# Sixteen gate tiles between the key and value tiles, and one plain row block instead of two, in a hybrid decoder step on eight cores

## The chip, the cores and the metric

One Trainium2 chip; the program runs on all 8 of its cores at once, each with its own share of the work and the same weights. The metric is the device time of the slowest core in microseconds, taken as the median of several runs. Engines are named as in the profile: PE is the matmul engine, DVE the vector engine, ACT the scalar engine, POOL and SP the two others, which here mainly issue transfers.

## What is computed

One layer of a decoder for a prompt of 512 tokens and 8 sample tokens (one per core), model width 1024. All three mixers read the same normalised input, projected by one wide matrix:

```python
xn = rmsnorm(h, norm_g)
parts = jnp.split(xn @ w_in, SPLIT_POINTS, axis=-1)
gates = tuple(jax.nn.sigmoid(parts[9 + i] + b_gate[i]) for i in range(N_BRANCH))
...
y_a = conv_mixer(conv_parts, ...)            # gated causal convolution of width 3
y_b = sb_attention(q, k, v, ...) @ w_br_sb   # stick-breaking attention, 8 heads
y_c = combine_groups(outs, lses) @ w_br_dil  # dilated windows (128,1), (512,4), (2048,16)
...
mixed = gates[0] * y_a + gates[1] * y_b + gates[2] * y_c
h = h + mixed @ w_out
h = h + jnp.square(jax.nn.relu(rmsnorm(h, g) @ w_up)) @ w_down
```

The outputs are the normalised h, the new keys and values, the sliding windows (old rows copied, one new row added) and the convolution's state.

## The kernel before

Each core owns 64 of the prompt's tokens (every eighth) and one sample token; 66 columns (W) with a pad. Keys and values of the stick-breaking attention and of the two finer dilated groups are made for all 512 tokens on every core; everything else for the 66 only.

The weights come as 148 tiles of 0.5 MB (TILES, cut out by `cut`), 128 partitions by 1024 columns, mostly two row blocks of 128 by 512 columns. `sk`, `sv`, `dk` and `dv` with chunk 0 are the key and value tiles for all tokens; `sq`, `dq`, `dk 1`, `dv 1` make the core's own queries, keys and values; `cc`, `ch`, `cb` feed the convolution; `g0`, `g1`, `g2` are the three gates, eight tiles each; `c`, `a`, `b` the three branch matrices; `out`, `up`, `down` the rest. SP loads them in pairs into a ring of 6 pairs (`ring`): load n is issued once pair n-6 is used up.

fp32 precision is made from three matmuls in fp32r: a weight block is split into a high part (ACT, `whi`, 5 buffers, `make_high`) and a low part (DVE, `rlow`, in place in the ring, `make_low`), the activations likewise, and PE does high x high, high x low, low x high. Some row blocks are plain instead: PE multiplies them in fp32 as they come, and ACT and DVE have nothing to do for them. Which ones is said by `WHOLE = (6, 7)` (row blocks 6 and 7 of eight in all tiles of width 1024 but the branches'), by `is_whole`, which adds blocks 2 and 3 of branch `b`, and by `WHOLE_HIDDEN` for `down`.

The order of the work is written out by hand. Every engine runs through the tiles u = 0 to 147: PE multiplies tile u, ACT makes the high part of tile u + 3, DVE empties the bank of a chunk that ended with tile u - 1 and makes the low part of tile u + 3. After tile u each engine does its share of the stages that `STAGES` puts at u (at u + 0.5: inside a key or value tile, after its first row block): `ks` sample keys and values, `sz`, `dz`, `st`, `so`, `do` the stick-breaking attention, `lx`, `ln`, `lt`, `lo` the prompt's dilated attention, `sl`, `sln`, `slt`, `slo` the sample's, `conv` the convolution; a name with `_` is the second half on another engine. `split_sb`, `split_dil` and `split_conv` split the branches' inputs. PSUM banks go round in four rings (`RINGS`): B (4 banks) and R (1) for keys, values and stages, M (2) for the other chunks.

In DRAM to DRAM copies POOL moves the old rows of the windows in 14 pieces (`copy_pieces`), each after a given tile; before that it gathers the sample's pages (`chunk`). Gate tiles 42 to 65 follow the convolution's tiles 30 to 41; the prompt's dilated attention runs as stages between tiles 41 and 58. Each gate chunk is emptied by DVE into `gate_in` with its bias added (`brow`), and ACT takes the tanh right after.

Of the kernel before, what the change touches and what calls it, by code (L numbers as in the profile page):

```python
# [19 lines left out]
P = 128  # L20
# [51 lines left out]
for _kind, _own in (("sv", [("dq", 0, COLS, k) for k in range(0, KC, 2)]),  # L72
                    ("dk", [("dq", 1, REST, 0), ("dq", 1, REST, 4), ("dk", 1, REST, 0), ("dk", 1, REST, 4)]),
                    ("dv", [("dv", 1, REST, 0), ("dv", 1, REST, 4)])):
    for _i, _k in enumerate(range(0, KC, 2)):
        cut(_kind, 0, KC, row_blocks=(_k,))
        if _i < len(_own):
            _own_kind, _chunk, _width, _own_k = _own[_i]
            cut(_own_kind, _chunk, KC, _width, (_own_k,))
for _t in range(4):  # L80
    cut("cc", _t, KC, P)
    cut("ch", _t, KC, P)
for _t in range(4):
    cut("cb", _t, KC, P)
for _b in range(3):
    for _n in range(2):
        cut(f"g{_b}", _n, KC)
# [15 lines left out]
WARM_UP = 17  # L103
SQUARES = 4
# [8 lines left out]
WHOLE = (6, 7)  # L113
# [56 lines left out]
def on_scalar(key):  # L170
# [7 lines left out]
STAGES = [(6, "ks", 0), (7, "ks_", 0), (7, "ok", 0), (13, "ks", 1), (13, "ks_", 1), (21, "ks", 2), (21, "ks_", 2), (25, "ok", 1),  # L178
          (27, "ks", 3), (27, "ks_", 3)]
STAGES += [(STAT_STEP + 0.5, "stat", 0), (8, "tq", 0), (10.5, "dz", 0), (10, "sz", 0), (12.5, "dz", 1), (12, "sz", 1),  # L180
# [5 lines left out]
           (29, "do_", 0), (30, "dred", 0), (31, "dred_", 0)]  # L186
STAGES += [(30, "tdq", 0), (31, "tdq_", 0), (31, "tdq", 1), (32, "tdq_", 1), (32, "tdk", 0), (33, "tdk_", 0), (34, "dvs", 0), (35, "dvs_", 0)]
# [63 lines left out]
def decoder_step(nc, x, o):  # L251
    ctx = ExitStack()
    with ctx:
# [40 lines left out]
        later = place("later", [P, P])  # L294
        selhd = place("selhd", [GH, 2, P])
        maskb = place("maskb", [P, S], BF16)
        sbias = place("sbias", [GH, NG * (P + 1)])
        kwin = place("kwin", [P, NG, 2, P])
        pages = place("pages", [P, PAGES], I32)
        pagef = place("pagef", [P, PAGES])  # L300
# [10 lines left out]
        put("ahead_of_vwin", [P, 3 * D])  # L311
# [222 lines left out]
        def rows_of(e):  # L534

            return slice(HD * e, HD * e + HD)
# [1378 lines left out]
```

## Time and profile before

| | us |
|---|---|
| median of 3 runs | 351.55 |
| lowest and highest run | 351.26, 352.53 |
| profiled execution | 350.68 |
| its span on the slowest core, from the first to the last instruction | 348.9 |
| spans of the 8 cores | 345.8 to 348.9 |
| PE busy | 336.5 (96%) |
| DVE busy | 243.7 (70%) |
| ACT busy | 191.1 (55%) |
| POOL busy | 46.9 (13%) |
| moved by DMA | 98.10 MB, mean 281 GB/s |

Busy time is an average over stages with different limits. A matmul's recorded end is modelled and reaches into the next one, so what a matmul costs is read from the distance of two starts, not from its duration. A fp32 matmul shows as two entries. In a window row the stage's length stands first, then each engine's busy time and instructions in the order PE, PEld (weight loads), DVE, ACT, POOL, the granted TensorE clock (1.00 is full speed), the busy share of the 16 DMA engines and what they moved.

### The profile page before, as it was taken

The numbers are of one execution on the slowest core, as the hardware profiler recorded it, in microseconds if no ns is written. First come the engines' busy times: TensorE is split into PE (matmuls) and PEld (weight loads), VectorE is DVE, ScalarE is ACT, GpSimd is POOL, SyncE is SP. The second block draws the span as 40 slices with busy tenths as digits, with TensorE's granted clock in tenths as the row PEclk, the third lists the DMA queues.
The fourth block names the chain that finished last, engine by engine and source line by source line (L and its number), as shares of the span: only waits on it lengthen the run. The fifth ranks groups of instructions, "written<-read, shape, count | busy, mean of one in ns | idle before, by whom it ended". The sixth has DMA issues, their size and how long they took to land.

```text
span 348.9 us, 4958 instructions; the slowest of 8 cores (345.8 to 348.9 us)
## 1 busy us (share of the span) xinstructions
PE 336.5 (96%) x1877; PEld 239.0 (69%) x1881; DVE 243.7 (70%) x330; ACT 191.1 (55%) x292; POOL 46.9 (13%) x62
## 2 busy tenths in 40 slices
PE   7799999999999999999999999989999999999993
PEld 7677667677989888899855654444545454656992
DVE  0689793458859662576989567897778776968662
ACT  2779543455474452454169555743566647766531
POOL 3007401437310273010000000000000000000000
PEclk9899999999999999999999999999999999999999
DMA  7999896786997579779999889999999999999931
GB/s 199 338 326 319 274 278 228 187 286 174 254 282 253 181 250 300 245 217 251 325 346 319 271 302 320 343 321 326 349 342 334 349 332 348 341 333 341 302 127 31
DMA packets 18365, 98.10 MB, mean 281 GB/s; under 512 B 2955, under 2 KB 3287, under 8 KB 9237
## 3 DMA queue, kind: packets, MB, share of 16 engines
q1 hardware_dynamic: 13973, 83.38, 72.7%
q0 software_dynamic: 3776, 13.89, 13.7%
q10 hardware_dynamic: 592, 0.51, 0.5%
q8 instruction: 15, 0.25, 0.3%
q14 instruction: 9, 0.07, 0.1%
HBM read 96.82 MB, written 6.44 MB: 296 GB/s over the span
## 4 chain that ended last, share of the span: by engine, by line
PE 82%; DVE 9%; issue 3%; ACT 3%; DMA 2%; DVEq 0%; ACTq 0%
PE bankM L1371 49%; PE bankB L1371 25%; DVE rlow L1001 4%; PE bankR L1371 3%; PE bankZ L1371 3%; DMA ring<-in_w_dram 2%; ACT whi L678 1%; PE bankB L1374 1%; PE bankR L1374 1%; DVE mtmp L1004 1%; DVE lg L1004 1%; DVE mix L1001 1%; DVE convt L1001 1%; DVE lstat L1262 1%; DVE convy L1001 0%
## 5 line engine op out<-in xcount | busy, mean ns | idle before, releaser
L1001 DVE TENSOR_TENSOR rlow<-ring,whi 128x1024 fp32r<-128x1024 f32 (+1 forms) x124 | 143.9, 1181 | 41.3 <-ACT whi L678 40.4
L678 ACT ACTIVATE whi<-ring 128x1024 fp32r<-128x1024 f32 (+1 forms) x124 | 122.1, 1018 | 34.4 <-DMA ring<-in_w_dram 23.4
L1371 PE MATMUL bankM<-whi,xm 128*66 128x512 f32 (+1 forms) x132 | 42.2, 383 | 0.0
L1371 PE MATMUL bankM<-whi,hids 128*66 128x256 f32 (+1 forms) x168 | 38.9, 324 | 0.0
L1371 PE MATMUL bankM<-whi,hgs 128*66 128x512 f32 x96 | 35.4, 422 | 0.1
L1371 PE MATMUL bankB<-xsh,whi 128*128 128x512 f32 (+1 forms) x64 | 25.4, 397 | 2.9 <-DVE xsl L1004 2.9
L1371 PE MATMUL bankM<-rlow,hids 128*66 128x256 f32 (+1 forms) x84 | 26.7, 318 | 0.0
L1371 PE MATMUL bankB<-whi,xsh 128*128 128x256 f32 (+1 forms) x72 | 26.3, 365 | 0.0
L1371 PEld LDWEIGHTS bankM<-whi,hids 128*66 128x66 f32 x168 | 21.9, 136 | 5.8 <-issue 0.6
L1371 PEld LDWEIGHTS bankM<-whi,xm 128*66 128x66 f32 x132 | 17.8, 136 | 11.8 <-issue 2.9
L1371 PE MATMUL bankB<-rlow,xsh 128*128 128x256 f32 (+1 forms) x72 | 24.8, 344 | 0.0
L1371 PE MATMUL bankB<-whi,xsl 128*128 128x256 f32 (+1 forms) x72 | 24.7, 344 | 0.0
L618 POOL DMA_INDIRECT kv<-in_kpool_dram,offs x16 | 18.1, 1131 | 46.1 <-DVE offs L1087 22.1
L1371 PE MATMUL bankB<-xsh,rlow 128*128 128x512 f32 (+1 forms) x64 | 24.2, 378 | 0.0
L1371 PE MATMUL bankB<-xsl,whi 128*128 128x512 f32 (+1 forms) x64 | 24.2, 378 | 0.0
L1371 PE MATMUL bankM<-rlow,xm 128*66 128x512 f32 (+1 forms) x66 | 23.8, 361 | 0.0
L1371 PE MATMUL bankM<-xm,whi 128*128 128x396 f32 (+1 forms) x72 | 21.1, 356 | 0.0
L618 POOL DMA_INDIRECT kv<-in_vpool_dram,offs x16 | 18.4, 1148 | 18.8 <-PE bankZ L1371 14.8
L1371 PEld LDWEIGHTS bankM<-whi,hgs 128*66 128x66 f32 x96 | 13.2, 137 | 10.6 <-issue 2.6
L1371 PE MATMUL bankM<-rlow,hgs 128*66 128x512 f32 x48 | 18.9, 393 | 0.0
L1371 PE MATMUL bankM<-ring,xw 128*66 128x512 f32 (+1 forms) x44 | 18.3, 537 | 0.0
L1371 PE MATMUL bankM<-xm,rlow 128*128 128x198 f32 (+1 forms) x72 | 17.6, 250 | 0.0
(267 smaller groups left out, 546.3 us busy)
## 6 DMA issues: line engine op xcount, KB each, us to landing
ring<-in_w_dram SPq DMA_DIRECT2D x71, 1024.0 KB, 7.7
ring<-in_w_dram SPq DMA_DIRECT2D x6, 512.0 KB, 8.9
xr<-in_x_dram SPq DMA_DIRECT2D x8, 257.0 KB, 10.0
out_win_k_dram<-in_win_k_dram POOLq DMA_DIRECT2D x3, 534.0 KB, 6.6
out_win_v_dram<-in_win_v_dram POOLq DMA_DIRECT2D x3, 534.0 KB, 8.1
brow<-in_bgate_dram SPq DMA_DIRECT2D x3, 264.0 KB
bias<-in_bias_dram SPq DMA_DIRECT2D x1, 704.0 KB, 16.5
out_win_k_dram<-in_win_k_dram POOLq DMA_DIRECT2D x1, 445.0 KB, 7.6
```

What stands on the lines that cost most here:

```text
L618: nc.gpsimd.indirect_dma_start(out=kv[:, n % 2, j, :], out_offset=None, in_=x["kpool" if n < 4 else "vpool"], in_offset=bass.IndirectOffse ...
L678: return nc.scalar.activation(out, in_, ACT.Copy, **kw)
L1001: return nc.vector.tensor_tensor(out, a, b, op)
L1004: return nc.vector.scalar_tensor_tensor(out, a, scalar, b, op0, op1)
L1262: nc.vector.tensor_reduce(lstat[:, jp, 0:1], lg[:, jp, :], AX.X, ALU.max, negate=True).then_inc(l_max, 1)
L1371: return nc.tensor.matmul(out, lhsT, rhs, start=start, stop=stop, **kw)
L1374: return nc.tensor.transpose(out, in_, ident[0:rows, 0:rows])
```

## The change

Four parts.

- Tiles: the sixteen tiles of `g0` and `g1` and the tiles of `dq` stand between the key and value tiles, two after each of `sv`, `dk` and `dv`; `dk 1` and `dv 1` follow after them. The convolution's tiles are now 46 to 57, `g2` 58 to 65; from the branches (66) on the order is as before.
- `WHOLE` is `(7,)`: row block 6 is split everywhere outside the branches. `is_whole` makes row blocks 2 and 3 plain in branch `a` too.
- Stages are put to other tiles, spread over the longer key and value part; the dilated attention runs at 49 to 62, and the tanh of the first four gate chunks is a stage of its own at tiles 60 to 63. Gate values live in `gates` and `last_gate`, with the bias loaded there first.
- Transfers: the copies of the windows go to tiles 0, 2, 5, 12, 18, 20, 30, 36 and 54 to 64 (at the last six: four pieces of 534 KB and two of 445 KB); the gates' biases are loaded after load 8, the tokens, the attention's bias and both windows (`kwin`, `vwin`) after load 24, `sbias`, `selhd` and the last gate's bias after load 27.

```diff
-for _kind, _own in (("sv", [("dq", 0, COLS, k) for k in range(0, KC, 2)]),
-                    ("dk", [("dq", 1, REST, 0), ("dq", 1, REST, 4), ("dk", 1, REST, 0), ("dk", 1, REST, 4)]),
-                    ("dv", [("dv", 1, REST, 0), ("dv", 1, REST, 4)])):
+BESIDE = {"sv": (("dq", 0, COLS), ("g0", 0, COLS)), "dk": (("g0", 1, COLS), ("g1", 0, COLS)),
+          "dv": (("g1", 1, COLS), ("dq", 1, REST))}
+for _kind, _chunks in BESIDE.items():
+    _own = [(kind, chunk, width, k) for kind, chunk, width in _chunks for k in range(0, KC, KC * P // width)]
     for _i, _k in enumerate(range(0, KC, 2)):
         cut(_kind, 0, KC, row_blocks=(_k,))
-        if _i < len(_own):
-            _own_kind, _chunk, _width, _own_k = _own[_i]
+        for _own_kind, _chunk, _width, _own_k in _own[2 * _i:2 * _i + 2]:
             cut(_own_kind, _chunk, KC, _width, (_own_k,))
+for _kind in ("dk", "dv"):
+    cut(_kind, 1, KC, REST)
...
-for _b in range(3):
-    for _n in range(2):
-        cut(f"g{_b}", _n, KC)
+for _n in range(2):
+    cut("g2", _n, KC)
...
-WHOLE = (6, 7)
+WHOLE = (7,)
...
-    return kind == "b" and kc in (2, 3) or kind not in ("a", "b", "c") and kc in WHOLE
+    return kind in ("a", "b") and kc in (2, 3) or kind not in ("a", "b", "c") and kc in WHOLE
...
-STAGES += [(41, "lx", 0), (42, "lx_", 0), (43, "lxe", 0), (43, "lx", 1), (44, "lx_", 1), (45, "ln", 0), (45, "lxe", 1), (46, "sl", 0),
-           (47, "ln", 1), (47, "lt", 0), (48, "lt_", 0), (48, "sl_", 0), (49, "sle", 0), (49, "lt", 1), (50, "lt_", 1), (50, "sln", 0),
-           (52, "slt", 0), (52, "lo", 0), (53, "slt_", 0), (53, "lo_", 0), (54, "slo", 0), (55, "slo_", 0), (56, "split_sb", 0),
-           (58, "split_dil", 0)]
+STAGES += [(49, "lx", 0), (50, "lx_", 0), (51, "lxe", 0), (50, "lx", 1), (51, "lx_", 1), (52, "ln", 0), (52, "lxe", 1), (53, "sl", 0),
+           (53, "ln", 1), (53, "lt", 0), (54, "lt_", 0), (54, "sl_", 0), (55, "sle", 0), (55, "lt", 1), (56, "lt_", 1), (56, "sln", 0),
+           (57, "slt", 0), (57, "lo", 0), (58, "slt_", 0), (58, "lo_", 0), (59, "slo", 0), (60, "slo_", 0), (61, "split_sb", 0),
+           (62, "split_dil", 0)]
+STAGES += [(60 + _n, "gate", _n) for _n in range(4)]
...
-                if n == KV_END // 2 + RING + 1:
-                    sp.wait_ge(tile_done, KV_END)
+                if n == GATE_BIAS_AT:
                     for b in range(2):
-                        sp.dma_start(brow[b][:], x["bgate"][b]).then_inc(brow_in[b], 16)
+                        sp.dma_start(gates[:, b, :], x["bgate"][b]).then_inc(gate_bias_in[b], 16)
+                if n == KV_END // 2 + 3:
                     sp.wait_ge(kv_used, 8)
                     sp.dma_start(xtok[:], x["xtok"]).then_inc(xtok_in, 16)
                     sp.dma_start(bias[:].rearrange("p a b -> p (a b)"), x["bias"]).then_inc(bias_in, 16)
+                    sp.dma_start(kwin[:], x["kwin"]).then_inc(kwin_in, 16)
                     sp.dma_start(vwin[:], x["vwin"]).then_inc(vwin_in, 16)
+                if n == KV_END // 2 + RING:
+                    sp.wait_ge(tile_done, KV_END)
+                    sp.dma_start(sbias[:], x["sbias"]).then_inc(sbias_in, 16)
+                    sp.dma_start(selhd[:], x["selhd"]).then_inc(selhd_in, 16)
+                    await_bank(sp, "sz3")
+                    sp.wait_ge(own_k_made, 1)
+                    sp.dma_start(last_gate[:], x["bgate"][2]).then_inc(gate_bias_in[2], 16)
...
-            copy_pieces(11)
+            copy_pieces(12)
             chunk(3)
             chunk(4)
-            copy_pieces(15)
+            copy_pieces(18)
             chunk(5)
-            copy_pieces(17, 19, 21, 23)
+            copy_pieces(20)
             chunk(6)
             chunk(7)
-            copy_pieces(26, 28, 30, 32, 34)
+            copy_pieces(30, 36, 54, 56, 58, 60, 62, 64)
...
-                if (b, n) == (0, 0):
-                    act.wait_ge(v_out, 16)
-                nc.scalar.activation(tg[:, b, COLS * n:COLS * n + COLS], gate_in[:, n, :], ACT.Tanh, scale=0.5).then_inc(gate_made, 1)
+                part = gate_columns(b, slice(COLS * n, COLS * n + COLS))
+                nc.scalar.activation(part, part, ACT.Tanh, scale=0.5).then_inc(gate_made, 1)
...
-                k = 4 - 2 * n
+                k = 4 - n
```

## Rows read from the trace of the kernel before

**Rows 1.** The windows by stage: length, busy us by engine, clock, DMA share, GB/s.
```profile
177.00:188.00 11.00, 10.58 (x60) 5.66 (x58) 9.55 (x15) 8.82 (x15) 0.00 (x0) 1.00 0.99 325
219.00:239.00 20.00, 18.46 (x78) 9.61 (x76) 18.35 (x22) 12.78 (x16) 0.00 (x0) 1.00 1.01 335
253.00:300.00 47.00, 46.88 (x199) 24.79 (x199) 36.38 (x46) 30.17 (x42) 0.00 (x0) 1.00 1.00 340
```

**Rows 2.** PE's waits, 163 to 240 us: line, for whom, total, times, longest.
```profile
PE bankM L1371 <- DVE mtmp L1004: 1.1, 1, 1.1
PE bankM L1371 <- DVE mixs L1004: 0.7, 1, 0.7
PE bankB L1374 <- DVE lg L1267: 0.4, 1, 0.4
PE bankB L1374 <- DVE slog L1004: 0.3, 1, 0.3
```

**Rows 3.** The timeline of PE in the MLP: start us, us, engine, line, operation.
```profile
281.37 0.39 PE L1371 MATMUL bankM<-rlow,hgs 128*66 128x512 f32 x1
...
282.52 1.88 PE L1371 MATMUL bankM<-ring,hg 128*66 128x512 f32 x4
...
284.47 0.40 PE L1371 MATMUL bankM<-rlow,hgs 128*66 128x512 f32 x1
```

**Rows 4.** The timeline of PE at the end of a convolution tile.
```profile
143.08 0.36 PE L1371 MATMUL bankM<-xm,whi 128*128 128x396 f32 x1
...
143.38 0.85 PE L1371 MATMUL bankM<-xw,ring 128*128 128x198 f32 x4
144.07 0.95 PE L1371 MATMUL bankB<-ones,oM 128*128 128x1 f32 x8
```

**Rows 5.** The timeline of PE: starts of two successive cb tiles, and four turns.
```profile
164.69 0.31 PE L1371 MATMUL bankM<-xm,whi 128*128 128x132 f32 x1
...
166.48 0.31 PE L1371 MATMUL bankM<-xm,whi 128*128 128x132 f32 x1
...
187.52 0.60 PE L1374 MATMUL bankB<-ident,lg 128*128 128x128 f32 x4
```

**Rows 6.** The timeline of DVE from the convolution to the sample's shares.
```profile
165.76 0.37 DVE L1310 COPY convu<-cvec 128x4 f32<-128x4 f32 x2
...
168.59 1.22 DVE L1001 TENSOR_TENSOR rlow<-ring,whi 128x1024 fp32r<-128x1024 f32 x1
169.73 0.29 DVE L1147 COPY convt<-bankM 128x132 f32<-128x132 f32 x1
...
170.92 2.35 DVE L1001 TENSOR_TENSOR rlow<-ring,whi 128x1024 fp32r<-128x1024 f32 x2
...
174.38 1.08 DVE L1004 SCALAR_TENSOR_TENSOR lg<-bankB,bias 128x512 f32<-128x512 f32 x2
...
176.29 1.22 DVE L1001 TENSOR_TENSOR rlow<-ring,whi 128x1024 fp32r<-128x1024 f32 x1
...
187.84 0.54 DVE L1004 SCALAR_TENSOR_TENSOR slog<-bankB,sbias 4x387 f32<-4x387 f32 x1
...
190.68 0.14 DVE L1278 RECIPROCAL sstat<-sstat 4x1 f32<-4x1 f32 x1
...
191.48 1.23 DVE L1001 TENSOR_TENSOR rlow<-ring,whi 128x1024 fp32r<-128x1024 f32 x1
```

**Rows 7.** The timeline of ACT: a high half after a wait, and the last.
```profile
175.00 1.06 ACT L678 ACTIVATE whi<-ring 128x1024 fp32r<-128x1024 f32 x1 [7.17 <-DMA ring<-in_w_dram]
...
334.34 1.04 ACT L678 ACTIVATE whi<-ring 128x1024 fp32r<-128x1024 f32 x1
```

**Rows 8.** The timeline of PE: the last, plain tile.
```profile
341.10 1.89 PE L1371 MATMUL bankM<-ring,hidw 128*66 128x256 f32 x8
```

**Rows 9.** The page's queues (packets, MB, share of time) and issues (size, landing).
```profile
q0 software_dynamic: 3776, 13.89, 13.7%
...
out_win_k_dram<-in_win_k_dram POOLq DMA_DIRECT2D x3, 534.0 KB, 6.6
```

More of the change, by code:

```diff
@@ L103 @@
 WARM_UP = 17
+GATE_BIAS_AT = 8
 SQUARES = 4
@@ L293, in decoder_step @@
         ones = place("ones", [P, P])
[L294 to L300, printed above, removed]
+        gates = place("gates", [W, 2, D])
         offs = place("offs", [P, PAGES], I32)
@@ L310, in decoder_step @@
         put = pages_of()
-        put("ahead_of_vwin", [P, 3 * D])
-        vwin = put("vwin", [P, NG, 2 * P])
+        put("ahead_of_kwin", [P, D + 2 * LW])
+        kwin, vwin = put("kwin", [P, NG, 2, P]), put("vwin", [P, NG, 2 * P])
         slots_of = region(2 * KC * S)
@@ L336, in decoder_step @@
         convv = put("convv", [P, 3 * W])
-        brow = [put(f"brow{b}", [W, D]) for b in range(2)]
-        put = slots_of()
-        put("ahead_of_bias2", [P, 10 + 2 * KC, 2, W])
-        brow.append(put("brow2", [W, D]))
+        sbias, selhd = put("sbias", [GH, NG * (P + 1)]), put("selhd", [GH, 2, P])
         stick_of = region(4608)
@@ L345, in decoder_step @@
         xsq, xacc, mask = put("xsq", [P, SQUARES, XW]), put("xacc", [P, OWN + XW]), put("mask", [P, S])
+        pages, pagef = put("pages", [P, PAGES], I32), put("pagef", [P, PAGES])
         put = stick_of()
@@ L350, in decoder_step @@
         slog = put("slog", [GH, NG * (P + 1)])
-        gate_in = put("gate_in", [W, 2, COLS])
         put = stick_of()
@@ L375, in decoder_step @@
         xvar, xscr = put("xvar", [P, NRS - RC]), put("xscr", [P, NRS - RC])
+        later, maskb = put("later", [P, P]), put("maskb", [P, S], BF16)
         put = lg_of()
@@ L413, in decoder_step @@
         x_in = [sem(f"x_in{i}") for i in range(KC)]
-        cvec_in, mask_in, pages_in, small_in, bias_in = (sem(n) for n in ("cvec_in", "mask_in", "pages_in", "small_in", "bias_in"))
+        cvec_in, mask_in, pages_in, later_in, bias_in = (sem(n) for n in ("cvec_in", "mask_in", "pages_in", "later_in", "bias_in"))
         w_last = [sem(f"w_last{i}") for i in range(HALVED)]
@@ L426, in decoder_step @@
         rs_made, gate_made, xtok_in, gfin_in = (sem(n) for n in ("rs_made", "gate_made", "xtok_in", "gfin_in"))
-        brow_in = [sem(f"brow_in{b}") for b in range(3)]
+        gate_bias_in = [sem(f"gate_bias_in{b}") for b in range(3)]
+        sbias_in, selhd_in = sem("sbias_in"), sem("selhd_in")
         xroot_made = sem("xroot_made")
@@ L532, in thrice, with gate_columns @@
             return ap.rearrange("p (r w) -> p r w", r=3)
+        def gate_columns(b, cols):
+            return gates[:, b, cols] if b < 2 else last_gate[:, cols]
         def rows_of(e):
@@ L739, in _ @@
             own_samples()
-            for name, dst in (("later", later), ("selhd", selhd), ("sbias", sbias)):
-                act.dma_start(dst[:], x[name]).then_inc(small_in, 16)
-            act.dma_start(kwin[:], x["kwin"]).then_inc(kwin_in, 16)
+            act.dma_start(later[:], x["later"]).then_inc(later_in, 16)
             def x_root(_):
@@ L908, in mix_high @@
             def mix_high(n):
-                key, k = f"tm{n}", 4 - 2 * n
+                key, k = f"tm{n}", 4 - n
                 src = wide(await_bank(act, key), 4, W)
@@ L976, in _ @@
                     conv_low(kind, n)
-                elif gated[0:1] == "g":
-                    gate(int(gated[1]), gate_chunk)
+                elif gated == "g2":
+                    gate(2, gate_chunk)
                 for stage, n in PLAN_HALF[u] + PLAN[u]:
@@ L1155, in take @@
                     b = int(kind[1])
-                    dve.wait_ge(brow_in[b], 16)
-                    if b:
-                        dve.wait_ge(gate_made, 2 * b + n - 1)
-                    stt(gate_in[:, n, :], await_chunk(dve, chunk)[0:W, :], rs[0:W, RC + 5:RC + 6], brow[b][:, COLS * n:COLS * n + COLS],
-                        ALU.mult, ALU.add).then_inc(taken(chunk), 1)
+                    dve.wait_ge(gate_bias_in[b], 16)
+                    part = gate_columns(b, slice(COLS * n, COLS * n + COLS))
+                    stt(part, await_chunk(dve, chunk)[0:W, :], rs[0:W, RC + 5:RC + 6], part, ALU.mult, ALU.add).then_inc(taken(chunk), 1)
                 elif kind in ("c", "a", "b"):
@@ L1164, in take @@
                     src = await_chunk(dve, chunk)[0:W, :]
-                    gate = tg[:, "abc".index(kind), cols]
+                    gate = gate_columns("abc".index(kind), cols)
                     dst = mix[:, cols] if kind == "c" else mtmp[:]
@@ L1391, in whole @@
                     return hg[:, kc - 4, :]
[L1392 to L1393 removed]
+                if kind in ("a", "b"):
+                    return {"a": convy, "b": osb}[kind][:, kc, :]
                 if kind == "down":
```

34 lines of the change are left out of this document (15 added, 19 removed), and 8 rows, old and new, of the table STAGES.

## The prediction, made before the result was known

> **What bounds the kernel now.** I read the windows by stage first, then PE's waits, then the timelines of PE, DVE and ACT. The windows show TensorE (PE) busy nearly all the time at a granted clock of 1.00, the upper level of 2.4 GHz: 46.88 of 47 us in most of the MLP [rows 1]. Only 10.58 of 11 us and 18.46 of 20 us are busy where the dilated attention and the branches run. The list of waits says who PE waits for there: VectorE (DVE), four times, 1.1 + 0.7 + 0.4 + 0.3 us, and for nobody later [rows 2]. So a microsecond of PE work saved anywhere is worth about one, as long as two neighbours keep up. DVE, which subtracts the high half from every split weight tile, is busy 18.35 of 20 us in the branches but 36.38 of 47 in the MLP. The DMA engines are at a share of 1.00 and 340 GB/s through the MLP [rows 1]. PE must therefore not outrun the loads by much.
>
> **The change, part by part.** The sum is made against the profiled execution, 350.68 us (span 348.9 and 1.78 around it); the median of the runs is 351.55, that is 0.87 more.
>
> Row block 6 becomes split. A split block is three matmuls. In the MLP five of 512 columns start within 281.37 to 282.52, so each takes 0.23 us and a split block 0.69. Two plain blocks run from 282.52 to 284.24 (the next row's 284.47 less one matmul of 0.23): 0.86 each [rows 3]. PE gains 0.17 us a block. 18 blocks of 512 columns change (sq, dq's first chunk, 6 gate chunks, 2 of out, 8 of up): -3.06 us. Three chunks are 256 wide; at half the columns I take half, 0.08 each: -0.24. In a convolution tile a split block takes 0.30 us and the two plain ones 0.69, so 0.05 is gained in each of eight tiles: -0.40 [rows 4]. The cb tiles I take as unchanged. Two blocks of branch a in each of two chunks go the other way, 4 x 0.17 = +0.68. Sum: -3.02 us, of which -1.36 falls in up, -0.34 in out and about -2.0 before the branches.
>
> What pays for it: each newly split half tile costs ACT a copy and DVE a subtraction of half a tile. DVE's subtraction of a whole tile is 1.14 us (168.59 to 169.73) [rows 6], so some 0.6. A chunk of up takes PE 18 x 0.23 + 2 x 0.86 = 5.9 us [rows 3] and some turns, and DVE is free (47 - 36.38) / 47 of it, 1.3 us [rows 1]: hidden. Without that cover it would cost 8 x 0.6 = 4.8 us.
>
> Branch blocks. Two plain tiles of branch a (68 and 73) take two subtractions of 1.14 us out of DVE's queue. The first PE wait, for a bank that DVE empties late (mtmp, 1.1), stood behind such a subtraction and should go. The second (mixs, 0.7) keeps its own queue ahead: one subtraction less (-1.14), the half tile of out added (+0.6), while PE's two plain tiles are 0.34 each longer. I leave 0.7 of the two: -1.07 us, bounds 0 and -1.77 [rows 2].
>
> The gate tiles. Moved, PE's matmuls cost the same: 16 tiles move from a stretch where PE is busy to one where it is busy. Between key and value tiles their ACT copy and DVE subtraction need no cover that is missing: a key or value tile takes PE over 4 us, and DVE's own part there is a few operations. Their tanh is put off to tiles 60 to 63, into ACT's slack (8.82 of 11 us busy at its fullest) [rows 1]. I take 0, with +0.5 as the upper bound. What counts is what no longer lies between: the dilated attention had 24 gate tiles to hide in, and now has the convolution and 8.
>
> Follow DVE from the sample logits (stage sl, tile 53) to the shares that PE turns (slt, tile 57). In DVE's order stand: logits 0.54 (187.84) and a maximum over the same columns, together 1.05, convolution 2.83 (165.76 to 168.59), one subtraction 1.14, emptying of cb 1.19 (169.73 to 170.92), one subtraction 1.14, shares 0.80 (190.68 to 191.48): 8.15 us [rows 6]. PE has four cb tiles of 1.79 (164.69 to 166.48) and two sets of turns at about 0.6: 8.4 us [rows 5]. But DVE comes late. The two logits passes, 1.91 each (174.38 to 176.29), fall into tiles of 2.4 us in which DVE has 1.8 of its own (a subtraction of 7/8 tile, 1.0, and on average 0.8 of the convolution's inputs): 2 x 1.3 = 2.6 behind, 0.6 regained in each of the next two tiles, 1.4 left. So PE waits 1.4 + 8.15 - 8.4 = 1.1 us, where the two waits lg and slog were 0.7: +0.4. Bounds: -0.7 (no lateness) and +3 (none regained and one more subtraction ahead).
>
> SP and POOL. The bias, windows and tokens (1.7 MB) go in one lot after load 24 instead of 22, and before those loads' waits pass anyway (the values' last sum is on PE at tile 37, load 24 needs tile 38). Before, a similar lot delayed a weight tile until ACT had waited 7.17 us for it [rows 7], and PE lost at most the 0.7 of rows 2: the ring absorbs it. On POOL six copies, four of 534 KB and two a sixth smaller (3.1 MB) [rows 9], move to tiles 54 to 64; nothing is queued behind them but the final wait.
>
> DMA is the term that the trace of before doesn't show. From tile 58 to the branches, 8 gate tiles take two chunks of 21 x 0.23 + 0.86 = 5.7 us [rows 3], 11.4 in all, room for 3.9 MB at 340 GB/s [rows 1]. Four copies, two of each size and 2.0 MB in sum, at the software queue's 13.89 MB in 13.7% of 348.9 us = 291 GB/s [rows 9], take room of 2.3; 1.6 MB, 3 tiles, remain against 8 consumed. Against these 5 tiles stand the sample's last sums, which hold PE up meanwhile, and a ring that starts fuller than it used to (slower tiles come before). I put the loads some 2 tiles (1.05 MB, 3.1 us) behind where they were at the branches. At the end of before, the last tile that is split is copied at 334.34, is ready 2.3 us later, and PE starts it 12 matmuls of 0.12 ahead of 341.10, at 339.7: 3 us to spare [rows 7, 8]. The stretch from the branches on gets shorter by 0.4 (0.68 - 1.07) + 0.34 + 1.36 = 2.1. So 3.0 - 2.1 - 3.1 = -2.2 at the old pace of the loads. That was the 82 tiles from the branches on, less some 8 that already lay in the ring, 74 x 0.524 = 38.8 MB, in the 117 us from about 217 to 334: 332 GB/s. At 340, which a full queue holds [rows 1], it takes 2.9 us less and nothing is lost. Bounds 0 and +2.5; I take +0.5, near the row of 340.
>
> The Trainium skill (HBM Reference, Specifications (TRN2)) gives a core about 358 GB/s when both cores of a pair stream. By that figure the loads would have room, the +0.5 would be 0 and the sum 0.5 lower; the rows at 340 with a share of 1.00 speak for a lower ceiling here [rows 1].
>
> Sum: -3.02 - 1.07 + 0.4 + 0.5 = -3.2 us, so 347.5 for the profiled execution and 348.3 for the median.
>
> **The rivals.**
> (a) Loads at the old pace. The tail starves and gives back 2.5 instead of 0.5: 350.3. For it: a DMA share of 1.00, and ACT's 7.17 us when loads once had company [rows 1, 7]. Against it: no PE wait on a load anywhere [rows 2].
> (b) DVE is the bound in the middle: tiles 49 to 60 hold conv, logits and shares without gate tiles between, and PE waits the full +3 instead of +0.4: 350.9. For it: DVE's 18.35 of 20 us under like density [rows 1]; against: that stretch cost PE only 1.8.
> (c) Slower: a copy inside the memory reads and writes there, and counts twice. Then 3.1 MB more is wanted from tile 54 on, 9.1 us at 340 GB/s; the four cb tiles with the attention's sums between them last some 12 us, room for 4.1 MB against 2.1 of weights and 1.2 of copies, so 0.8 MB (2.4 us) of it finds room there. The ring's spare tiles are already spent in the sum, so PE stands 6.7 us: 355.0. It decides as soon as the copies' real pace falls below some 200 GB/s. Against it: the software queue's 291 [rows 9]; but that mixes in gathered pages. 
> (d) All waits and the DMA term vanish: -3.02 - 1.77 - 0.7 = -5.5 at most, -5 with something left: 346.5.
>
> **How the numbers follow.** The forecast, 347 to 349.7: 0.47. (a) 0.17, (b) 0.14, (c) 0.10, (d) 0.12. The range leaves out (c) and the far end of (d): 346.2 to 351.5. About 0.5% (1.76 us) is what a measurement of this kernel can tell from no change; faster by more means below 349.8. The forecast and (d), with a few hundredths of (a) and (b) that fall short of their price, give 0.63; the rest of (a) and (b) 0.27; (c) 0.10.
>
> **What the profile will show.** A chunk of up takes 0.17 us less. In the branches the wait mtmp is gone and mixs is under 1. Around tile 57 PE waits about 1 us for slog or sself. Early stages show PE busy throughout with gate tiles in place. ACT's waits for the ring grow between the gates and the end, without PE following. The forecast is wrong if PE shows waits on loads of over a microsecond, or on DVE in the middle for over 3 us.

## The result, and the profile after

The changed kernel takes 358.96 us in the median (358.13 to 359.28, 4 runs), the kernel before 351.99 on the same chip: ratio 1.0199, interval 1.0171 to 1.0227. It is slower by 7.0 us where 3.2 less were forecast. The profiled execution is one of 358.92 us (span 357.1). Ratios and their intervals, here and below, are formed over the runs in the faster of two states that this program shows, so a ratio can differ by a few tenths of a per cent from the quotient of the medians beside it.

The page of the changed kernel first: the clock in 40 slices of 8.9 us, the chain that ended last, the software queue and the loads with their median time to landing.

```profile
PEclk9899999999999999999999589989999999999998
...
q0 software_dynamic: 3776, 13.89, 14.1%
...
PE 73%; DVE 11%; DMA 10%; issue 3%; ACT 2%; DVEq 0%; ACTq 0%
...
ring<-in_w_dram SPq DMA_DIRECT2D x71, 1024.0 KB, 10.5
```

One slice, from 196 to 205 us, has half of TensorE's clock. A tenth of the chain is waiting for transfers (2% before), and a weight pair needs 10.5 us to land (7.7 before). Where that is shows in the windows by stage on core 7, the slowest (columns as in [rows 1]):

```profile
177.00:188.00 11.00, 11.00 (x82) 10.08 (x81) 10.59 (x21) 5.73 (x11) 0.69 (x1) 1.00 0.53 196
188.00:198.00 10.00, 9.05 (x85) 8.81 (x83) 9.48 (x23) 5.98 (x12) 1.04 (x2) 1.00 0.74 246
198.00:208.00 10.00, 10.00 (x35) 7.68 (x36) 4.26 (x8) 2.50 (x6) 0.00 (x0) 0.50 0.90 234
...
222.00:234.00 12.00, 10.30 (x37) 4.38 (x35) 7.01 (x9) 3.83 (x4) 0.00 (x0) 1.00 1.00 287
234.00:246.00 12.00, 9.60 (x32) 4.34 (x32) 9.86 (x14) 7.95 (x11) 0.00 (x0) 0.86 0.98 324
253.00:300.00 47.00, 46.15 (x210) 25.75 (x208) 40.22 (x53) 34.64 (x52) 0.00 (x0) 1.00 1.00 343
```

Two places are new. From 198 to 208 us TensorE is busy all the time, but at 0.50, its lower level of 1.2 GHz: 10 us in which it does the work of 5. From 222 to 246 it stands 4.1 of 24 us, with the DMA engines full (1.00, 0.98) but moving 287 and 324 GB/s, where they hold 343 in the MLP and held 335 from 219 to 239 us before [rows 1]. TensorE's waits behind 160 us on the same core (columns as in [rows 2]):

```profile
PE bankM L1368 <- DVE mix L1003: 2.1, 1, 2.1
PE bankM L1368 <- DVE mixs L1003: 1.4, 1, 1.4
PE bankM L1368 <- DVE rlow L1000: 1.3, 2, 0.7
PE bankB L1371 <- DVE sself L1277: 0.9, 1, 0.9
PE bankM L1368 <- DVE hgs L1000: 0.9, 1, 0.9
PE bankB L1371 <- DVE mix L1000: 0.8, 1, 0.8
```

All are put down to VectorE, which is not short of time (7.01 of 12 us). It stands in its own order behind a subtraction whose high half ScalarE could not copy yet (3.1 us idle before the one at 232.43); ScalarE's timeline, with the waits for the ring (compare [rows 7]):

```profile
225.66 1.06 ACT L680 ACTIVATE whi<-ring 128x1024 fp32r<-128x1024 f32 x1 [1.93 <-DMA ring<-in_w_dram]
231.34 1.06 ACT L680 ACTIVATE whi<-ring 128x1024 fp32r<-128x1024 f32 x1 [4.63 <-DMA ring<-in_w_dram]
235.12 1.06 ACT L680 ACTIVATE whi<-ring 128x1024 fp32r<-128x1024 f32 x1 [2.73 <-DMA ring<-in_w_dram]
```

So the waits of mix and mixs are late loads passed on. The half clock begins at TensorE's wait for sself. Its timeline there on core 7, and after the line of dots on core 3, which has the same wait and keeps its clock:

```profile
197.97 0.47 PE L1371 MATMUL bankB<-ident,slog 4*128 4x4 f32 x3 [0.95 <-DVE sself L1277]
198.37 2.50 PE L1368 MATMUL bankB<-lT,v 128*128 128x128 f32 x10
...
195.90 0.34 PE L1371 MATMUL bankB<-ident,slog 4*128 4x4 f32 x3 [0.97 <-DVE sself L1277]
196.22 1.35 PE L1368 MATMUL bankB<-lT,v 128*128 128x128 f32 x10
```

The ten sums take 2.50 us on one core and 1.35 on the other. Two of the eight cores (3 and 6) keep the full clock and end at 349.1 and 350.1 us (346.1 and 345.8 before), the others at 351.5 to 357.1.

The work itself did get shorter. Two starts of the plain block in the changed kernel's MLP, one chunk of up apart (compare [rows 3]):

```profile
277.88 1.02 PE L1368 MATMUL bankM<-ring,hg 128*66 128x512 f32 x2
...
283.81 1.02 PE L1368 MATMUL bankM<-ring,hg 128*66 128x512 f32 x2
```

That is 5.93 us a chunk. Before it was 6.14 (282.52, the start of the plain blocks in [rows 3], to 288.66, the next).

### The profile page after: what moved, and what is told of

Read it like the earlier page. It is cut to its first block, busy times and chain, and to the rows that moved or that the text cites. A ratio compares the mean times of both kernels' runs of the same rounds, so it can differ in the third digit from the quotient of the medians.

```text
span 357.1 us, 5045 instructions; the slowest of 8 cores (349.1 to 357.1 us)
## 1 busy us (share of the span) xinstructions
PE 340.1 (95%) x1898; PEld 244.2 (68%) x1898; DVE 255.1 (71%) x347; ACT 201.5 (56%) x308; POOL 50.8 (14%) x62
## 3 DMA queue, kind: packets, MB, share of 16 engines
q1 hardware_dynamic: 14133, 83.78, 72.5%
HBM read 96.82 MB, written 6.44 MB: 289 GB/s over the span
## 4 chain that ended last, share of the span: by engine, by line
PE 73%; DVE 11%; DMA 10%; issue 3%; ACT 2%; DVEq 0%; ACTq 0%
PE bankM L1368 40%; PE bankB L1368 25%; DMA ring<-in_w_dram 10%; DVE rlow L1000 5%; PE bankR L1368 4%; PE bankZ L1368 3%; ACT whi L680 1%; DVE convu L1000 1%; PE bankB L1371 1%; PE bankR L1371 1%; DVE h L1000 1%; DVE lg L1003 1%; DVE convt L1000 0%; DVE mix L1000 0%; DVE convy L1000 0%
## 5 line engine op out<-in xcount | busy, mean ns | idle before, releaser
L1000 DVE TENSOR_TENSOR rlow<-ring,whi 128x1024 fp32r<-128x1024 f32 (+3 forms) x140 | 155.0, 1135 | 56.7 <-ACT whi L680 55.8
L680 ACT ACTIVATE whi<-ring 128x1024 fp32r<-128x1024 f32 (+3 forms) x140 | 132.2, 981 | 46.5 <-DMA ring<-in_w_dram 39.5
L1368 PE MATMUL bankM<-whi,xm 128*66 128x512 f32 (+1 forms) x154 | 48.8, 381 | 0.0
L1368 PE MATMUL bankM<-whi,hgs 128*66 128x512 f32 x112 | 39.9, 414 | 0.9 <-DVE hgs L1000 0.9
L1368 PEld LDWEIGHTS bankM<-whi,xm 128*66 128x66 f32 x154 | 21.3, 140 | 12.3 <-issue 2.9
L620 POOL DMA_INDIRECT kv<-in_kpool_dram,offs x16 | 22.0, 1377 | 47.7 <-PE bankZ L1368 22.9
L1368 PE MATMUL bankM<-rlow,xm 128*66 128x512 f32 (+1 forms) x77 | 28.5, 371 | 0.0
L1368 PE MATMUL bankM<-xm,whi 128*128 128x396 f32 (+1 forms) x84 | 24.3, 355 | 0.0
L1368 PE MATMUL bankM<-rlow,hgs 128*66 128x512 f32 x56 | 22.0, 393 | 0.0
L1368 PEld LDWEIGHTS bankB<-whi,xsh 128*128 128x128 f32 x72 | 14.6, 202 | 4.9 <-issue 2.6
## 6 DMA issues: line engine op xcount, KB each, us to landing
ring<-in_w_dram SPq DMA_DIRECT2D x71, 1024.0 KB, 10.5
bias<-in_bias_dram SPq DMA_DIRECT2D x1, 704.0 KB, 10.8
```

Of the source, the lines that this page charges most:

```text
L620: nc.gpsimd.indirect_dma_start(out=kv[:, n % 2, j, :], out_offset=None, in_=x["kpool" if n < 4 else "vpool"], in_offset=bass.IndirectOffse ...
L680: return nc.scalar.activation(out, in_, ACT.Copy, **kw)
L1000: return nc.vector.tensor_tensor(out, a, b, op)
L1368: return nc.tensor.matmul(out, lhsT, rhs, start=start, stop=stop, **kw)
```

## The experiments

Theory C: the copies at tiles 54 to 64 take the DMA engines from the weight loads, and TensorE starves in the branches. Theory K: the loss is TensorE's wait for sself with the lower clock behind it. Each run is compared with the kernel before on its own chip. The first eight ran on two chips that grant less: before takes 357.2 and 359.4 us there. The other ten ran on chips where before takes 351.5 to 352.1. The change itself was not run on the chip of e1 to e4. The same window of core 0, first of the changed kernel on the chip of 359.4, then on one that grants the full clock (the last four columns: POOL, clock, DMA share, GB/s):

```profile
20.00:36.00 16.00, 16.00 (x64) 11.95 (x63) 14.94 (x27) 11.73 (x21) 9.73 (x6) 0.81 0.99 334
```

```profile
20.00:36.00 16.00, 16.00 (x74) 12.12 (x72) 14.94 (x27) 12.46 (x22) 9.24 (x6) 1.00 0.98 331
```

The mean clock is 0.81 there, with TensorE never idle, against 1.00. The Trainium skill (TensorE: Matmul & The Clock Gate, Seeing it yourself) tells of a peak-current limiter that takes a whole die to 13/16 of the clock, 0.8125; the row at 0.81 agrees with it. That it is this limiter was not tried, and on the other chips eight busy cores kept 1.00 in that window.

### Late copies, alone and taken away

The kernel before with nothing but its six copies late:

```diff
-            copy_pieces(17, 19, 21, 23)
+            copy_pieces(17, 19, 21)
...
-            copy_pieces(26, 28, 30, 32, 34)
+            copy_pieces(54, 56, 58, 60, 62, 64)
```

> The kernel before with its last six cache copies at tiles 54 to 64, as the change has them, instead of 23 to 34; nothing else of the change. Theory C: the loads fall behind in the branches here too, though the ring had 24 gate tiles ahead of them: 354 to 357, with waits of ScalarE for the ring behind tile 60. Theory K: 351 to 352. My recorded forecast for this part alone would be 352.

Measured: 371.89 us, 1.0366 (1.0297 to 1.0435) of before, where theory C expected at most 357 against 352 (1.014). Its waits of TensorE and two windows, on core 6:

```profile
PE bankM L1371 <- DVE mtmp L1004: 6.9, 1, 6.9
PE bankM L1371 <- DVE gate_in L1004: 5.5, 1, 5.5
```

```profile
208.00:222.00 14.00, 13.28 (x48) 6.61 (x46) 7.21 (x8) 5.06 (x6) 1.82 (x4) 0.92 0.97 236
222.00:234.00 12.00, 7.25 (x20) 3.96 (x21) 5.24 (x6) 4.97 (x5) 0.00 (x0) 0.72 0.99 226
```

The copies alone make a slower kernel, with engines full at 236 and 226 GB/s, and the clock falls behind the waits here too (0.72). In the changed kernel, without them or earlier:

```diff
-            copy_pieces(30, 36, 54, 56, 58, 60, 62, 64)
+            copy_pieces(30, 36)                               # e2
+            copy_pieces(30, 33, 36, 39, 42, 45, 48, 51)       # e1
```

> The changed kernel without its last six cache copies (3.1 MB of the caches are not written). It prices the copies whole. Theory C: as in the run with the copies at tiles 30 to 51 or up to 1 us faster, 347 to 353, and the ring's loads land in 8 us at the median instead of 10.5. Theory K: 358 to 360, since the wait for sself has nothing to do with transfers. If it is over 2 us faster than the run with the earlier copies, these cost time there too.

> The changed kernel with its last eight cache copies at tiles 30 to 51 instead of 30, 36 and 54 to 64; nothing else differs. Theory C (the late copies starve the weight loads): ScalarE's waits for the ring of 1 to 5 us behind tile 62 go, TensorE's waits at mix, mixs and hgs go with them, the stretch from the first branch product to the first column of up falls from 43.4 us on core 7 (41.1 on core 3) to about 37, so 352 to 354 if the granted clock still falls to 0.50 behind the wait for sself, and 348 to 349 if it does not. Theory K (TensorE's wait of 1 us for sself and the clock of 0.50 behind it are the whole loss): no change, 358 to 360. A third view, that sixteen gate tiles among the keys and values have used up the loads' slack there: the copies now starve that part, and the loss only moves, 356 to 359 with waits before tile 54.

Without them 355.7 and 356.1 us against 357.22 of before, 0.996 by these two runs and so where theory C put it: nothing of the wait for sself (1.0 us on core 5) changed, but the branches wait only 0.9 for mixs and 0.9 for hgs. Earlier: 361.68, 1.0106 (1.0078 to 1.0135). The branches are free of waits over 1 us, but new ones stand in the convolution (convu 1.2, convv 0.7 on core 6), and the one for sself grows to 2.0: the third view had the place right. A copy costs there as well.

### The order around the wait

```diff
+cut("g2", 0, KC)
 for _t in range(4):
     cut("cb", _t, KC, P)
-for _n in range(2):
-    cut("g2", _n, KC)
+cut("g2", 1, KC)
```

> The changed kernel with the first four of its eight late gate tiles ahead of the last four convolution tiles (cb at tiles 58 to 61), and the two splits of the branches' inputs three stages later. VectorE then reaches the shares of the sample's logits before TensorE wants to turn them. Theory K: the wait of 0.95 us for sself is gone, the granted clock stays 1.00 from 185 to 215 us on all cores, and 4 to 5 us of the slowest core come back: 353 to 355, with the waits in the branches as they are (about 4 us). Theory C: the clock stays too, but TensorE reaches the branches earlier with as many loads, so the waits there grow by what the clock gave back: 357 to 359.

359.37 us, 1.006 (1.0031 to 1.0089). Both missed: the wait stayed (0.8 us; a gate tile takes TensorE some 1.5 us against 1.79 of a cb tile [rows 5], so VectorE won nothing), and the clock fell later, behind the sums, in the cb tiles: 0.65 from 204 to 218 us on core 5. Next come the changed kernel itself, and the sums two tiles later, behind two gate tiles:

```diff
-           (57, "slt", 0), (57, "lo", 0), (58, "slt_", 0), (58, "lo_", 0), (59, "slo", 0), (60, "slo_", 0), (61, "split_sb", 0),
-           (62, "split_dil", 0)]
+           (59, "slt", 0), (59, "lo", 0), (60, "slt_", 0), (60, "lo_", 0), (61, "slo", 0), (62, "slo_", 0), (63, "split_sb", 0),
+           (64, "split_dil", 0)]
```

> The changed kernel itself, unedited, as the base for the three runs beside it, since the chip of the last four runs granted a lower clock (0.95 to 0.98 over a whole run) than the one of the first pages. Theory C (the late copies) and theory K (clock behind the wait) both expect 1.02 of the kernel before, 1.015 to 1.03.

> The changed kernel with the turn of the sample's shares, the dilated sums and what hangs on them two tiles later, so that two gate tiles (512 columns a matmul) stand between the last convolution tile and the sums (128 columns a matmul); copies as in the change. Theory K: the wait for sself is gone, the granted clock does not fall to 0.50 between 195 and 215 us, and 3 to 5 us of the slowest core come back: 0.987 to 0.992 of the unedited change. Theory C: the loads behind are what limits, so TensorE only comes to the same late tiles earlier: within 0.3% of the unedited change.

The change: 360.87, 1.0033 (1.0001 to 1.0066), not 1.02: on this chip the kernel before loses clock as well (359.39 us). The change has its wait for sself here too, with a clock of 0.66 to 0.89 on the eight cores from 195 to 210 us; why it costs less against before is open. With the later sums 361.14, 1.005 (1.0021 to 1.008). The wait and the lower clock between 195 and 210 us are gone on all eight cores, and nothing is won: TensorE now stands 5.4 us for mtmp in the branches (core 1). Theory K had the mechanism, theory C the time. With the copies earlier as well:

```diff
-            copy_pieces(20)
+            copy_pieces(20, 22, 24)
...
-            copy_pieces(30, 36, 54, 56, 58, 60, 62, 64)
+            copy_pieces(30, 32, 34, 36, 38, 40)
```

> As the run with the later sums, and the copies at tiles 20, 22, 24, 30, 32, 34, 36, 38 and 40 instead of 20, 30, 36 and 54 to 64: both suspected losses are taken out, and the copies keep clear of the convolution tiles, in which the last run with earlier copies waited. If the two together are the whole loss: 0.985 to 0.99 of the kernel before, near the 348 of the recorded forecast. If the copies cost as much among the keys and values: 1.00 to 1.01 of before.

358.2 and 361.9 us against 359.39: two runs, near the case in which the copies cost as much there. Nine copies between 95 and 155 us are too many; two windows of TensorE's busy time before the place where it waits, and ScalarE's wait behind them (core 0):

```profile
135.00:150.00 15.00, 15.00 (x97) 10.83 (x96) 10.88 (x13) 6.73 (x11) 1.57 (x3) 1.00 0.98 232
150.00:165.00 15.00, 15.00 (x123) 14.74 (x122) 9.39 (x12) 7.04 (x14) 0.53 (x1) 1.00 0.97 234
```

```profile
175.54 0.95 ACT L680 ACTIVATE whi<-ring 128x896 fp32r<-128x896 f32 x1 [7.23 <-DMA ring<-in_w_dram]
```

The engines are full at 232 and 234 GB/s, and TensorE then stands 4.6 us. Then the change with block 6 plain (`WHOLE = (6, 7)` and the sizes that follow from it):

> The changed kernel with row block 6 plain again (two plain blocks, as before); gate tiles, copies and branch blocks stay as the change has them. The recorded forecast priced the split of block 6 at -3.7 us of TensorE work. If that comes through to the end: 1.01 of the unedited change (3 to 4 us slower). Theory C holds that the part behind the branches is limited by the loads, whose bytes the split does not change: there the longer chunks of up only fill TensorE's waits, and the run is 0 to 2 us slower, by what lies ahead of tile 58 alone.

361.97, 1.0075 (1.0049 to 1.0101), against 1.0033: 1.1 us slower than the change by the medians, with intervals that overlap, where the full gain of the split would be 3.7: most of it does not come through.

### Chips that grant the full clock

Copies at the end instead (30, 36, 48, 51, 137, 139, 141, 143), with the later sums:

> As the run with the later sums, and six of the copies at tiles 48, 51, 137, 139, 141 and 143 instead of 54 to 64, so that four run when the last weights have been asked for. Theory C+K (late copies and the clock behind the wait, each for itself): no wait for sself, granted clock 1.00 from 190 to 215 us, TensorE idle in the branches and out about 1.5 us as in the run without the late copies (6 to 7 with the later sums alone), and no 4 to 5 us of new waits in the convolution as with the copies among keys and values: 0.985 to 0.995 of the kernel before. If the end of the kernel now waits for the copies, the last stretch is 2 to 5 us longer than the 45 us of before.

357.55, 1.014 (1.0089 to 1.0191). The middle has neither wait nor lower clock, branches and out wait 1.8 us, and at the last chunk of up its core 0 is at 289.64 us, where before was at 293.98 (core 3). The end gives it all back: the last loads share the engines with the copies, and TensorE waits 9.1 us for low halves (core 7).

```profile
320.00:335.00 15.00, 12.51 (x99) 11.44 (x97) 9.41 (x10) 6.13 (x6) 2.10 (x4) 1.00 0.98 234
```

The wait alone, without moving anything past a gate tile: a swap at tile 57.

```diff
-           (57, "slt", 0), (57, "lo", 0), (58, "slt_", 0), (58, "lo_", 0)
+           (57, "lo", 0), (57, "slt", 0), (58, "lo_", 0), (58, "slt_", 0)
```

> The changed kernel with the dilated sums ahead of the turn of the sample's shares at tile 57, a swap on TensorE and ScalarE alone: the sums (3.6 us) cover VectorE's lateness, so TensorE's wait of 0.95 us for sself goes, while the narrow matmuls (66 to 132 columns in the convolution's cb, 128 in the sums) still follow each other. If the wait is what the lower clock follows: granted clock 1.00 from 190 to 215 us on every core. If it is the stretch of narrow matmuls: the clock falls to 0.50 on most cores as in the change, 2 to 5 us of TensorE time lost there.

One run, 356.76 us against 351.52. The narrow matmuls follow each other as in the change, the wait is gone, and from 195 to 210 us all eight cores are busy 15.00 of 15 us at 1.00. Its core 2, and core 0 of the changed kernel in the same stretch:

```profile
195.00:210.00 15.00, 15.00 (x106) 12.49 (x106) 12.65 (x28) 9.69 (x19) 1.58 (x3) 1.00 0.88 216
```

```profile
195.00:210.00 15.00, 14.03 (x68) 11.20 (x67) 8.43 (x18) 5.26 (x9) 0.63 (x2) 0.66 0.77 213
```

So it is the wait, among narrow matmuls, that the lower clock followed on these chips. The time came back as a wait of 5.7 us for mtmp.

Then the work alone: the kernel before with block 6 split (`WHOLE = (7,)`), and with branch a's blocks plain too (the convolution's result `convy` in a place of its own):

> The kernel before with row block 6 split, nothing else of the change: tiles, copies, gates and branch blocks as before. The recorded forecast priced this part at -3.7 us of TensorE work, hidden on ScalarE and VectorE: 0.988 to 0.993 of the kernel before if it all arrives. Theory C (loads nearly bind behind the gates, 3 us to spare at the end) lets through 2 to 3 us: 0.991 to 0.996. A rival, that VectorE's longer subtractions in the branches and the middle make new waits: 0.998 to 1.005.

> As the run of the kernel before with block 6 split, and blocks 2 and 3 of branch a plain (with the convolution's result in a place of its own): the change without its moves of gate tiles and copies. The recorded forecast gave the branch blocks -1.07 us of waits against +0.68 us of work, so within 1 us of the run beside it; the wait mtmp (1.1 us) gone and mixs under 1 us. If moves of gates and copies are the whole loss, this is the best of all runs: 0.985 to 0.992 of the kernel before.

351.30 us, 0.9993 (0.9975 to 1.0011), and 350.77, 0.9981 (0.9964 to 0.9997). The chunks of up are shorter (38.2 us from first to last instead of 39.9), but the split is eaten elsewhere. TensorE's waits, the first run's and below them the second's (core 0 of each):

```profile
PE bankM L1371 <- DVE mixs L1004: 1.4, 1, 1.4
PE bankB L1374 <- DVE lg L1267: 1.3, 1, 1.3
PE bankM L1371 <- DVE mtmp L1004: 1.1, 1, 1.1
...
PE bankB L1374 <- DVE slog L1004: 1.0, 1, 1.0
PE bankM L1371 <- DVE hgs L1001: 0.8, 1, 0.8
```

```profile
PE bankB L1375 <- DVE lg L1268: 1.3, 1, 1.3
PE bankB L1375 <- DVE slog L1005: 1.0, 1, 1.0
...
PE bankM L1372 <- DVE mixs L1005: 1.0, 1, 1.0
PE bankM L1372 <- DVE hgs L1002: 0.9, 1, 0.9
```

Against [rows 2], lg and slog grow from 0.7 to 2.3 us and hgs is new. The plain blocks of branch a take mtmp away, as forecast. With the gate tiles still behind the convolution, the gain did not come through.

### Both causes out

The later sums, and the copies where the DMA engines had room in the run with the copies at the end:

```diff
-            copy_pieces(30, 36, 54, 56, 58, 60, 62, 64)
+            copy_pieces(30, 33, 36, 44, 48, 51, 54, 57)       # e14; e13: 8 and 22 more, then 30, 36, 44, 49, 53, 56
+            copy_pieces(30, 36)                               # e15
```

> The changed kernel with the later sums, and the copies at tiles 0, 2, 5, 8, 12, 18, 20, 22, 30, 36, 44, 49, 53 and 56: where the DMA engines' share was below 0.8 in the run with the copies at the end (70 to 85, 110 to 120, 130 to 140, 155 to 165 and 190 to 210 us). That run was 4 to 5 us ahead of the kernel before at the end of up (289.7 against 294.1 us on its fastest cores) and lost it in the last 20 us to the copies. If the gaps take them: 0.985 to 0.99 of before, TensorE idle under 1 us between 160 us and the branches, under 2.5 us in branches and out. If a copy costs wherever it runs: new waits of 2 to 5 us in the convolution or the branches, 0.995 to 1.005.

> As the run beside it with other places for the copies: 0, 2, 5, 12, 18, 20, 30, 33, 36, 44, 48, 51, 54 and 57, so none is earlier than in the change. The convolution has five of them (44 to 57) instead of four. If the gaps take them: within 0.3% of the run beside it. If the convolution has no more room than for two: 2 to 4 us longer, as waits for convu or convv behind 168 us, or as idle time of 4 to 6 us in the branches.

> The changed kernel with the later sums and without its last six copies (3.1 MB of the caches are not written): the floor, with both suspected losses taken out. Both theories: TensorE's work of 330.5 us, idle time of 6 to 7 us (4 of it at the start, as in the kernel before), no clock lost in the middle: 345 to 347, or 0.982 to 0.987 of before. If a loss remains (0.995 or more), a third cause is in the change, and its place is where TensorE idles in this run.

> As the run with the spread copies, with row block 6 plain as in the kernel before. It prices the split of block 6 with both losses out of the way. The recorded forecast: 3.7 us slower than the run with the spread copies (1.0% of the time), 1.36 of it in up. If VectorE's longer subtractions or the loads take the gain, as in the kernel before with block 6 split (0.9993): within 0.3%.

| run | median us | of before (median 351.92) |
|---|---|---|
| e13, copies spread | 347.59 | 0.9898 (0.9871 to 0.9925) |
| e14, copies by threes | 347.11 | 0.9885 (0.9844 to 0.9925) |
| e15, no late copies | 346.62 | 0.9850 (0.9824 to 0.9876) |
| e16, as e13, block 6 plain | 349.38 | 0.9917 (0.9891 to 0.9943) |

All three with all copies beat both kernels. Without late copies and without the wait (e15) the time, 0.985, is where both theories put the floor (0.982 to 0.987), and no third loss shows. Core 0 of e14 in the stretches that were broken before, and all of TensorE's waits behind 160 us (core 7):

```profile
208.00:222.00 14.00, 14.00 (x58) 7.60 (x57) 11.20 (x19) 10.90 (x16) 0.00 (x0) 1.00 1.00 351
222.00:234.00 12.00, 12.00 (x52) 6.25 (x51) 11.83 (x15) 6.07 (x10) 0.00 (x0) 1.00 0.97 311
234.00:246.00 12.00, 11.08 (x48) 5.70 (x46) 8.73 (x13) 7.30 (x10) 0.00 (x0) 1.00 1.00 340
```

```profile
PE bankM L1368 <- DVE mixs L1003: 0.9, 1, 0.9
PE bankM L1368 <- DVE hgs L1000: 0.9, 1, 0.9
```

The queues of e14, and of e15, which lacks six copies (packets, MB, share of 16 engines' span of 344.4 and 345.0 us):

```profile
q1 hardware_dynamic: 14133, 83.78, 75.1%
q0 software_dynamic: 3776, 13.89, 15.0%
```

```profile
q1 hardware_dynamic: 14133, 83.78, 73.7%
q0 software_dynamic: 3136, 10.79, 11.6%
```

The copies' own packets take 51.7 - 40.0 = 11.7 us (11.8 in the mean of the eight cores, 10.8 to 13.0). What they cost the loads beside them these rows leave uncertain: the same 83.78 MB take 258.6 - 254.3 = 4.3 us longer here, but core for core the difference goes from -5.7 to +7.0, with a mean of 2.8. By the means it is 14.6 us for 3.1 MB, 212 GB/s. Once the gaps take them, that costs 0.5 us by the medians (347.11 against 346.62), which is within the noise. The pages count a copy in both directions: 96.82 MB read from the memory and 6.44 written in e14, 93.73 and 3.34 in e15.

By the Trainium skill (HBM Reference, Specifications (TRN2)) the two cores of a domain share its bandwidth. With 3.1 MB read and 3.1 MB written, 6.2 MB at 343 GB/s would be an estimate of 18 us, one pass 9. The 14.6 lies between; where the engines are full, two passes fit, as e18 shows below.

Block 6 with nothing else in the way: e16 spends 39.8 us from first to last chunk of up where e13 spends 38.0, but 36.0 in branches and out where e13 spends 37.9, since it waits there 0.3 us instead of 1.8 (core 0 of each). Of the 3.7 us expected of the split, 1.8 arrive by the medians and 0.7 by the ratios, whose intervals overlap.

Last, each cause alone on chips with the full clock:

> The changed kernel with the copies at tiles 0, 2, 5, 12, 18, 20, 30, 33, 36, 44, 48, 51, 54 and 57, and the sums where the change has them. What is left of the loss is the wait for sself with the clock behind it. Theory K: TensorE waits 0.9 to 1.7 us there, 1.5 to 5 us of its time are lost at a clock of 0.50 behind it on most cores, and the run is 3 to 5 us slower than with the later sums too: 0.997 to 1.003 of before. If the wait alone costs (no lower clock without the late copies): 0.991 to 0.993.

> The changed kernel with the later sums, and the copies at 54 to 64 as in the change. What is left of the loss is the copies. Theory C: idle time of 5 to 8 us in branches and out, 1.5 to 3 us of TensorE's time at a lower clock behind these waits, and 1.010 to 1.018 of before; the swap of sums and turn with the late copies came to 356.8 us. If it lies under 1.005, the copies need the earlier wait to do harm.

| of before | sums as in the change | sums two tiles later |
|---|---|---|
| copies at 54 to 64 | 1.0199 (the change) | 1.0158 (1.0122 to 1.0194) |
| copies by threes | 1.0004 (0.9987 to 1.0020) | 0.9885 (0.9844 to 0.9925) |

The late copies cost 2.7% with the sums out of the way (1.0158 - 0.9885), 9.6 us of 352, by the intervals give or take 1.9; the wait 1.2% (1.0004 - 0.9885), 4.2 us, give or take 1.5, for 1.0 us of standing. Together they cost 3.1%, 11.1 us, less than 13.8; that a TensorE which loses time in the middle gives the loads time to catch up is argued from this, not shown. The later sums alone, on core 2:

```profile
198.00:208.00 10.00, 10.00 (x57) 6.79 (x55) 6.29 (x13) 5.92 (x10) 1.21 (x3) 1.00 0.98 242
208.00:222.00 14.00, 14.00 (x60) 7.87 (x60) 9.96 (x17) 8.92 (x13) 0.94 (x2) 1.00 0.97 220
222.00:234.00 12.00, 5.97 (x19) 2.94 (x18) 5.38 (x7) 2.13 (x3) 0.00 (x0) 0.79 0.98 303
```

In 24 us at a share of 0.98 and 0.97 the engines move 10 x 242 + 14 x 220 = 5.5 MB; at the 343 of full loads and this share it would be 8.0. Those 2.5 MB are 7.3 us, and TensorE stands 6.0 of the next 12. The same 24 us by queue (packets, MB, share of the time):

```profile
q1 hardware_dynamic: 591, 3.04, 50.7%
q0 software_dynamic: 499, 2.44, 46.8%
```

The copies take 46.8% of 24 us, 11.2 us, which is 217 GB/s. The loads beside them take 12.2 us for 3.04 MB, which at 343 GB/s would be 8.9. So 2.44 MB of copies cost 14.5 us, 168 GB/s: what twice as many bytes of loads take (14.2).

Starts in VectorE's timeline of the first branch sum (mix), and of the first and last chunk of up (ut), with the rest to the end of the span, show where each kernel gains or loses (slowest cores):

| us | to first mix | to first ut | to last ut | rest | span |
|---|---|---|---|---|---|
| before, core 0 | 219.9 | 37.1 | 39.9 | 51.9 | 348.9 |
| the change, core 7 | 221.8 | 43.4 | 38.3 | 53.6 | 357.1 |
| e17, core 1 | 221.4 | 37.8 | 38.0 | 51.9 | 349.1 |
| e18, core 2 | 217.2 | 46.9 | 39.6 | 51.8 | 355.4 |
| e14, core 7 | 216.6 | 37.9 | 38.0 | 51.9 | 344.4 |

## Why the prediction was wrong

The step that failed is the DMA term: +0.5 with bounds 0 and +2.5. The runs put 9.6 us there, give or take 1.9. Two things in it were wrong. The copies were priced at the mean of the software queue, 291 GB/s [rows 9], a mean over gathers and copies spread over the whole run, in which neither the engines' time per copied byte nor what the copies do to the loads beside them can be seen; where the engines are full they cost 168 (e18), and spread over gaps 212 (e14 less e15). And the pace of 340 that a full queue holds [rows 1] was taken for the time of the copies too, when the very stretch that had them ran at 242 and 220 (e18). Rival (c), a copy counts twice, was the mechanism, given 0.10 and 6.7 us: it came, larger, and it was to decide below some 200 GB/s, as the 168 are.

The second miss is in the middle. The wait was forecast as 1.1 us and came at 0.95 on core 7; its price of +0.4 took a wait to cost its length. With the clock behind it, it cost 4.2 us. No rival had this.

Right: the work of a chunk. A chunk of up lost 0.21 us (0.17 forecast); the wait for mtmp went (it comes back only where loads are late); mixs is under 1 us where loads are on time (0.9); the keys and values ran with gate tiles between them without a new wait of a microsecond; ScalarE's waits for the ring grew as foretold, but TensorE followed them, which the text had named as the sign of its failure. The term of the branch waits (-1.07) came to nothing: hgs, 0.9 us, is new, from the longer split of h behind out, whose half tiles were priced as hidden; so the split gave 0.7 to 1.8 us instead of 3.7 (e16 against e13). The gate tiles, taken as 0, seem to be worth more than that: with them in front of the convolution the waits for lg and slog are gone in e14, and it is 0.9885 of before where the split and the branch blocks alone reach 0.9981, 3.4 us. That this is the gate tiles' doing is argued, since e14 has stages and copies in other places too.

With both misses out, 0.9885 of 351.55 is 347.5 us, near the 347.5 to which the forecast comes without its terms for DMA and middle (351.55 - 3.02 - 1.07 = 347.46). The nearness is partly luck: the table's e14 gained 3.3 us ahead of the branches and 1.9 in up, lost 0.8 between, where -2.0, -1.36 and -0.73 were forecast.

Open: which of the two, wait or width of the matmuls, carries the lower clock on the chips that grant less (in e3 it fell some 9 us behind the wait, on core 5), and why cores with the same wait keep their clock or lose it.

## What to carry to other kernels

Price a transfer by the time of all queues in a stretch where the engines are full, or by the difference of two profiles with and without it over all cores, and not by its queue's mean; where the engines were full, a copy inside the memory cost about twice the time of a load of its bytes. Move it where the share is below one and the buffers ahead are full, because a stretch whose loads are already at a share of 1.00 pays for it in full, and engines far down the chain show the wait under another name. A wait of TensorE between narrow matmuls can cost several times its length, so look at the granted clock behind it, and put independent work in front of it, as the swap of two steps did here.

## What had not been expected of the hardware

- Behind a wait of 0.95 us between matmuls of 66 to 132 and of 128 columns the granted clock was 0.50 for some 10 us on core 7; from 195 to 210 us it was 1.00 on two of the change's cores, 0.89 on one and 0.66 on five. Behind the 1.1 us for mtmp in the kernel before, between matmuls of 512 columns, it stayed at 1.00 [rows 1, 2].
- Where the DMA engines were full, copies inside the memory moved 217 GB/s in their own time and the loads beside them 250, against 343 of loads alone: 2.44 MB of copies cost 14.5 us (e18, core 2). Spread over gaps, six copies of 3.1 MB took 11.8 us of the engines' own time in the mean of the eight cores (e14 less e15).
- The same change is 1.0199 of before on one chip and 1.0033 on another, where the kernel before itself takes 359.4 us and loses clock as well.
